# Row scaling of batch 0's later tiles on GpSimd instead of VectorE, in one layer of a hybrid Fourier and retention backbone

**Profiler page.** One profiled execution on the slowest core, in us unless ns is written; L12 is line 12 of the kernel. 1 busy time (PEld: TensorE's weight loads), 2 busy tenths in 40 slices (PEclk: granted clock), 3 DMA queues, 4 the chain that ended last, 5 costly groups with the idle time before them and its releaser, 6 DMA issues.

```text
span 755.8 us, 13633 instructions; the slowest of 8 cores (746.8 to 755.8 us)
## 1 busy us (share of the span) xinstructions
PE 611.7 (81%) x4272; PEld 355.5 (47%) x4272; DVE 406.2 (54%) x929; ACT 407.3 (54%) x779; POOL 108.0 (14%) x301
## 2 busy tenths in 40 slices
PE   0328667979799797799888899989989898778994
PEld 0315444655566454445444455645646455443441
DVE  2034655675766752412466655665766652424876
ACT  6038844473662952554777656284572852643332
POOL 4000021222213130000012121212213121000000
PEclk9999979999999999999999999999999998999998
DMA  8999556069993047530199996003000018440784
GB/s 184 178 205 309 89 69 101 1 90 162 168 158 67 2 65 101 130 68 1 58 219 214 180 137 87 2 1 112 1 2 2 1 22 136 116 62 1 235 294 166
DMA packets 30305, 79.35 MB, mean 105 GB/s; under 512 B 2966, under 2 KB 13462, under 8 KB 30108
## 3 DMA queue, kind: packets, MB, share of 16 engines
q1 hardware_dynamic: 14988, 49.62, 26.1%
q0 software_dynamic: 15248, 28.88, 25.3%
HBM read 77.99 MB, written 25.17 MB: 136 GB/s over the span
## 4 chain that ended last, share of the span: by engine, by line
PE 57%; DVE 12%; DMA 10%; ACT 10%; issue 9%; POOL 1%; DVEq 1%; another core or an unknown queue 0%; SPq 0%; ACTq 0%; POOLq 0%
PE ps L629 14%; PE ps L705 11%; ACT R L890 8%; PE ps L637 6%; DMA R<-w_in 6%; PE ps L510 6%; PE ps L612 4%; DVE R L1092 4%; DMA R<-R 4%; DVE R L1084 3%; DVE R L1089 2%; PE ps L566 2%; PE ps L657 2%; ACT L890 1%; PE ps L647 1%
## 5 line engine op out<-in xcount | busy, mean ns | idle before, releaser
L890 ACT ACTIVATE R<-ps 128x512 bf16<-128x512 f32 (+6 forms) x366 | 217.2, 626 | 289.2 <-PE ps L629 99.8
L629 PE MATMUL ps<-R 128*128 128x384 bf16 x1024 | 188.8, 333 | 24.0 <-DMA R<-w_in 10.5
L629 PEld LDWEIGHTS ps<-R 128*128 128x128 bf16 x1024 | 97.9, 100 | 87.9 <-issue 33.3
L1084 DVE TENSOR_TENSOR R<-R 128x1024 bf16<-128x1024 bf16 (+4 forms) x212 | 111.9, 567 | 23.3 <-ACT R L890 12.4
L1092 DVE SCALAR_TENSOR_TENSOR R<-R,ps 128x128 f32<-128x128 f32 x240 | 83.3, 347 | 76.6 <-PE ps L657 45.1
L705 PE MATMUL ps<-R 128*128 128x512 bf16 x512 | 113.3, 379 | 0.3 <-DVE R L1084 0.3
L475 POOL CAST R<-R 128x128 bf16<-128x128 f32 x240 | 72.5, 303 | 258.3 <-DVE R L1092 258.2
L890 ACT ACTIVATE R<-R 128x512 bf16<-128x512 bf16 (+7 forms) x164 | 96.1, 624 | 6.5 <-DMA R<-x 2.2
L1084 DVE TENSOR_TENSOR R<-ps,R 128x512 bf16<-128x512 f32 (+2 forms) x82 | 50.3, 633 | 57.4 <-PE ps L540 48.2
L705 PEld LDWEIGHTS ps<-R 128*128 128x128 bf16 x512 | 49.4, 98 | 57.6 <-issue 1.3
L890 ACT ACTIVATE R<-ps,R 128x128 bf16<-128x128 f32 (+1 forms) x138 | 56.4, 517 | 24.9 <-DVE R L1092 23.8
(11 more groups left out here) (70 smaller groups left out, 505.7 us busy)
## 6 DMA issues: line engine op xcount, KB each, us to landing
R<-x SPq DMA_DIRECT2D x48, 512.0 KB, 7.1
out<-R POOLq DMA_DIRECT2D x16, 512.0 KB, 9.3
out<-R SPq DMA_DIRECT2D x16, 512.0 KB, 4.1
R<-w_in POOLq DMA_DIRECT2D x6, 1024.0 KB, 18.9
R<-w_ada POOLq DMA_DIRECT2D x8, 512.0 KB, 24.0
R<-w_out POOLq DMA_DIRECT2D x2, 2048.0 KB, 18.6
R<-R SPq DMA_DIRECT2D x64, 64.0 KB
R<-ctx SPq DMA_DIRECT2D x4, 512.0 KB, 14.6
```

The costliest lines, as they stand in the source:

```text
L629: ins = e.matmul(ps[k][:, 0:384], M.hT[:, ic, t * 128:(t + 1) * 128], W(ic, 1024 + h * 512, 1408 + h * 512), start=ic == 0, stop=ic == 7)
L890: return e.activation(out=out, in_=in_, func=func, **kw)
L1084: return e.tensor_tensor(out=out, in0=in0, in1=in1, op=op)
```

**Timings so far.**

| | us |
|---|---|
| median of 3 runs (lowest, highest) | 754.97 (754.52, 755.84) |
| the profiled execution | 758.14 |
| its span, slowest core (core 2) | 755.8 |
| spans of the eight cores | 746.8 to 755.8 |

**Reference program.**

```python
def rms_norm(x, gain):
    xf = x.astype(jnp.float32)
    y = xf * lax.rsqrt(jnp.mean(xf * xf, axis=-1, keepdims=True) + EPS)
    return (y * gain.astype(jnp.float32)).astype(x.dtype)
...
        h_c = modulate(rms_norm(ctx, g_pre[layer]), shift_c, scale_c)
        fc_in, fc_gate, qc, kc, vc, rc_gate = jnp.split(h_c @ w_in[layer], IN_SPLITS, axis=-1)
        ret_c, st_fwd, st_bwd = bidirectional_retention(
            split_heads(qc) * QK_SCALE, split_heads(kc), split_heads(vc),
            decay_logit[layer], zero_state, zero_state)
        h = modulate(rms_norm(x, g_pre[layer]), shift, scale)
        f_in, f_gate, q, k, v, r_gate = jnp.split(h @ w_in[layer], IN_SPLITS, axis=-1)
        q = axial_rotary(split_heads(q), row, col) * QK_SCALE
        k = axial_rotary(split_heads(k), row, col)
        ret, _, _ = bidirectional_retention(q, k, split_heads(v), decay_logit[layer], st_fwd, st_bwd)
        y = jnp.concatenate([fourier_branch(f_in, f_gate, w_fourier[layer]),
                             gated_retention(ret, r_gate, ret_gn_gain[layer])], axis=-1) @ w_out[layer]
        x_next = x + gate * rms_norm(y, g_post[layer])
```

**Change tried.** Tiles 4 to 19 are scaled by GpSimd; VectorE keeps tiles 0 to 3. The reciprocals get a buffer for each of the ten pairs. The weight loads that waited ahead of GpSimd's retention work now stand in its order behind the scaling of tile 11 and of tile 19.

```diff
--- before.py
+++ after.py
@@ -214,6 +214,7 @@
         self.eps = v32(take(4), 1)
         self.ssq, self.sd, self.rs, self.oss, self.osd, self.ors = [[v32(take(8), 2) for _ in range(2)]
                                                                     for _ in range(6)]
+        self.rs0 = [v32(take(8), 2) for _ in range(10)]
         P0 = self.P0 = self.off
         self.WINF = v16(o_WINF, 8 * 1024).rearrange("p (k c) -> p k c", k=8)
         self.WINR = [v16(o_WINR + 8192 * h, 8 * 512).rearrange("p (k c) -> p k c", k=8) for h in range(4)]
@@ -438,12 +439,6 @@
         dma(out=out, in_=in_).then_inc(s.up("const", s.total.get("const", 0), by=16), 16)
 
 
-    q.wait_ge(("xn0", 11))
-    load_head(0, 1)
-    q.wait_ge(("xn0", 19))
-    dma(out=M.WADG, in_=wada_v[:, :, 2048:3072]).then_inc(s.up("wadg", by=16), 16)
-    load_head(0, 2)
-
     def loads(b, h, sd, p):
 
         if b == 0 and (h, sd, p) == (1, 0, 0):
@@ -475,7 +470,20 @@
                 e.tensor_copy(out=M.S[:, sd, to, :], in_=M.st[sd][c % 2]).then_inc(s.up("cast%d" % sd, b, h, to), 1)
             loads(b, h, sd, p)
 
-        retention_order(b, ST=ST)
+        def SCL(u):
+            if u >= 4:
+                q.wait_ge(("rs0", u // 2))
+                q.wait_ge(("xT0", u - 4))
+                e.tensor_scalar(out=M.xn0[u % 4], in0=M.xa[u % 12], scalar1=M.rs0[u // 2][:, u % 2:u % 2 + 1], scalar2=None,
+                                op0=ALU.mult).then_inc(s.up("xn0", u), 1)
+            if u == 11:
+                load_head(0, 1)
+            if u == 19:
+                q.wait_ge(("xn0", 19))
+                dma(out=M.WADG, in_=wada_v[:, :, 2048:3072]).then_inc(s.up("wadg", by=16), 16)
+                load_head(0, 2)
+
+        retention_order(b, SCL=SCL, ST=ST)
         if b == 0:
             q.wait_ge(("xcopy",))
             for t in range(NT):
@@ -1129,13 +1137,13 @@
 
         def RS(k):
             q.wait_ge(("sd0", k))
-            e.reciprocal(out=M.rs[k % 2], in_=M.sd[k % 2]).then_inc(s.up("rs0", k), 1)
+            e.reciprocal(out=M.rs0[k], in_=M.sd[k % 2]).then_inc(s.up("rs0", k), 1)
 
         def SCL(u):
+            if u >= 4:
+                return
             q.wait_ge(("rs0", u // 2))
-            if u >= 4:
-                q.wait_ge(("xT0", u - 4))
-            ts(M.xn0[u % 4], M.xa[u % 12], M.rs[u // 2 % 2][:, u % 2:u % 2 + 1], None, ALU.mult).then_inc(
+            ts(M.xn0[u % 4], M.xa[u % 12], M.rs0[u // 2][:, u % 2:u % 2 + 1], None, ALU.mult).then_inc(
                 s.up("xn0", u), 1)
 
         def ADA():
```

**Outcome.** Slower: a run takes 2.5% more time than it did.

The changed kernel takes 776.67 us (median; 774.88 us at the lowest) against 755.38 us for the kernel before on the same chip. The ratio is 1.0254 (95% interval 1.0226 to 1.0282), so it is slower by 2.5%, 19.2 us of 755.4 us; the forecast was 763.0 us in a range up to 769.0 us. The medians are over all five executions of each kernel; one of the changed kernel's (811.12 us) fell in a slower state of the chip, with a lower granted clock on four cores, and the ratio leaves it out. The profiled execution's slowest core spans 773.2 us, its granted clock averages 0.960 (before 0.973).

The account below looks back on a forecast made before the run. From 53 to about 105 us, TensorE waits on the latency of batch 0's scalings. Five tile pairs at 1.9 + 1.3 + 0.3 + 1.9 + 1.9 (7.3 us) plus 0.7 us clock add 8 us to 755.0: 763.0 us, range 758.8 to 769.0.

Parts of the forecast that it names:

- the 8 us that were forecast: Whole kernel: 7.3 us for five tile pairs and 0.7 us for the clock, on 755.0 us.
- the term for a tile on GpSimd: Normalization of batch 0: scaling 1024 elements on GpSimd takes an estimated 1.7 us, against 0.71 us before.
- the cheap side of that doubt: GpSimd scalings: 300 ns nearly all fixed cost, 0.8 us a tile, paid for by earlier VectorE rotations; kernel 754.8 us.
- the dear side: GpSimd beside VectorE: both engines may hold each other up, which would make the kernel 768 us.
- pattern of which stretches grow: Pairs from 8, 9 on: most of five pairs' delay on the path, 7.3 us; tiles 16 and 17 hide.
- the same slacks: Slack in TensorE's waits taken off the second and third of five pairs, leaving 1.3 and 0.3 us of 1.9.
- Tiles 4 to 7: Start of the GpSimd scalings: ready before their transposes are reached, so they cost nothing.
- The clock: Granted clock, already 0.79 from 95 to 105 us: thinner TensorE work may keep it low longer, 0.7 us.
- VectorE's relief: VectorE during normalization: its freed time is worth at most some tenths of a microsecond.
- The two engines at once: GpSimd and VectorE working together may hold each other up, which would make the kernel 768 us.

**Why the prediction was wrong in size.**

The direction was right and so was the place; the time, 776.7 us against a forecast of 763.0 us, lies outside the range, and the loss is 2.4 times the 8 us that were forecast.

**The main cause.** GpSimd takes 2.84 us to scale a tile that VectorE scales in 0.71 us, and the scaling sits in a loop that TensorE waits for: square and root on ScalarE, reciprocal, two scalings, transposes, eviction, projections, and again ScalarE. A pair of tiles therefore takes 5.7 to 6.5 us instead of 1.42. TensorE waited 6.6 us for scalings before the change and 22.3 us after it, on the same stretch, and the last transposes came 19.85 us later, which the kernel's end shows as 19.2 us. That the length of the scaling alone does this was shown with GpSimd taken out again: with each tile scaled four times on VectorE, 5.59 us of work a pair, the kernel took 2.89% (2.23% to 3.54%) more than before, against 2.54% for the change. That stand-in has 3.8 us of its own at the pair 16, 17, where VectorE's other work queues behind the scalings; its other stretches lost 19.7 us, those of the change 20.7. With all scalings once on VectorE and only the weight loads in their new order it took 1.0003 times the time before.

**The step that failed** is the term for a tile on GpSimd. The forecast said: 98 ns for one element and 300 ns for 128, hence 1.59 ns an element and 1.7 us a tile, 1.9 us more for a pair (3.4 less 1.42 is 2.0; this slip is about half a microsecond over five pairs). The two numbers came from a memset and a cast, and the sum needed a multiplication by a scalar. Measured in the kernel, the cast itself takes 1.01 us for 1024 columns (so the line from a memset to a cast of 128 columns was too steep) and the scaling 2.84 us (the operation is dearer). A pair costs 4.3 us more, and not 1.9. With a plain cast in place of the scaling, the same move of the tiles to GpSimd took 0.9979 times the time before (0.9927 to 1.0030): the loss comes from the price of the operation. Why this form is so dear on GpSimd no run shows. Neither error could be seen in the trace before, which had no such operation; the forecast named only the cheap side of that doubt (0.8 us a tile, 754.8 us) and, on the dear side, only that the two engines might hold each other up. The dear side was the one that came. The Trainium skill bears on this in "GPSIMD Engine Reference", section 3.1: it gives about 2.6 cycles an element for an elementwise operation with two inputs on GpSimd and 1.8 for the best loop, at 1.2 GHz, hence an estimate of 1.5 to 2.2 us for 1024 columns from that page alone. The trace puts the product of two tensors inside that range (1.89 us), though below the 2.2 us of its two-input figure, and the multiplication by a scalar outside it: 2.5 ns a column is 3.0 cycles, above both figures; there the measurement decides.

**What held.** Most of the pattern of which stretches grow. The forecast gave pair 8, 9 its full price, pair 10, 11 and pair 12, 13 less, 14, 15 the full price, 16, 17 nothing (it hides behind the context projection) and 18, 19 the full price: 1.9, 1.3, 0.3, 1.9, 0 and 1.9 us. Measured from reciprocal to reciprocal the losses were 6.4, 3.2, 0.5, 4.6, 0.0 and 4.7 us. With the measured 4.3 us for a pair and the same slacks (0.6 us for 10, 11 and 1.6 us for 12, 13) the forecast's own sum would have been 4.3 + 3.7 + 2.7 + 4.3 + 4.3 = 19.3 us, against 19.4 us measured for these five. That match of the totals is partly luck, as two errors cancel. Pair 8, 9 lost 2.1 us more than so computed: 1.7 us of it is the clock (transposes in 1.01 instead of 0.61 us, and the first half of the projections 1.3 us slower), the rest mostly that its scalings took 6.03 us instead of 5.67. Pairs 12, 13 and 14, 15 together lost 5.1 us and not 7.0. The forecast added the two pairs as if each had its own delay. But GpSimd scaled the four tiles without a gap, in 12.18 us, and only the first 6.45 us are in the chain; tile 15 was ready at 101.37 us, just as TensorE came to it at 101.40 us. So it was pair 12, 13 that was paid for and 14, 15 that hid, the other way round from the forecast. It is a near tie: with transposes of no use put into TensorE's waits, and so the clock back, TensorE waited 1.54 us for tile 15.

**Tiles 4 to 7** were said to cost nothing, as they are ready before their transposes. At 2.84 us each the four took 11.3 us, until 59.2 us, and TensorE waited 1.46 us for tile 7. The slack that the forecast saw was there for 1.7 us a tile and was used up at 2.84: the same error again.

**The clock** had been given 0.7 us. TensorE, starved, fell to 1.2 GHz in part of the stretch: the granted clock was 0.76 from 66 to 80 us and 0.71 from 80 to 95 us, where it had been 1.00, and the 16 matmuls behind pair 8, 9 took 4.60 us instead of 2.76. With transposes of no use in TensorE's waits the granted clock in these windows was 1.00 and 0.89, and the way from the first projection to the last transposes was 67.4 instead of 69.4 us, 2.0 us shorter. The whole kernel gained only about 1.1 us, within the uncertainty. So the clock is a consequence of the waits and a small part of the loss, though more than the 0.7 us of the forecast in this stretch; how much of it is left at the kernel's end stays open.

**VectorE's relief** had been put at some tenths of a microsecond at most. Its busy time fell from 406.2 to 396.9 us, and in the stretch of the normalization its waits for transposes rose from 9.8 to 31.3 us. No run measures the relief by itself; with tiles this dear on GpSimd nothing of it can be seen.

**VectorE's relief** was worth nothing, as forecast. Its busy time fell from 406.2 to 396.9 us, and it spent the difference waiting for transposes.

**The two engines at once** was the forecast's worry on the dear side. It is real but small in this kernel: 16 scalings of 2.84 us would take 45.4 us and took 46.7, so 1.3 us. The stretched ones ran beside VectorE's rotations, which have two inputs in SBUF: the pair 8, 9 took 6.03 us instead of 5.67, and the four rotations beside it 3.00 us instead of the 2.16 us that they took with GpSimd idle. The effect is larger where the scalings themselves run side by side. With only the odd tiles on GpSimd, a tile took 3.34 us there when VectorE's scaling ran beside it, and VectorE's took 1.61 us instead of 0.75 when GpSimd had started first. The Trainium skill, "SBUF — State Buffer", section "Who interferes with whom", has the rule: GpSimd shares a pair of SBUF ports with VectorE's two-port modes, and whichever starts first holds the pair for its whole instruction. The trace agrees in that each engine was held up by the other when it came second. It doesn't show a hold for the whole instruction: VectorE's scaling of 1.61 us began 0.30 us behind GpSimd's and ended 1.18 us ahead of its end (84.24 against 85.42 us), as far as spans on GpSimd can be read so finely.

**What to carry to other kernels.**

Price an operation on another engine by a row of that very operation, form and size, or leave the range open to both sides: on GpSimd 1024 columns from f32 to bf16 took 1.01 us as a cast, 1.89 us as a product of two tensors and 2.84 us as a multiplication by a scalar. Before work is moved from a half-idle engine, ask whether its busy time or its latency is what others wait for; VectorE was busy for half of the span, and what counted was the 1.42 us between a reciprocal and two tiles. Adding up the losses pair by pair, with each wait's slack, gave most of the pattern even where the price was wrong, so it pays to do it first and to insert the price as an unknown. But look again at neighbouring steps once the price is known: when the new engine is still busy with one pair as the next becomes ready, their losses no longer add, here 5.1 us and not 7.0.

**What the runs showed of the hardware that was not expected.**

- A multiplication by a scalar on GpSimd costs 2.5 ns a column from 512 to 1024 columns, and takes 708, 913, 1552 and 2840 ns for 128, 256, 512 and 1024 columns; a constant in place of the factor in SBUF took 2757 ns, 3% less, in the one tile that had it. It is dearer than the product of two tensors with one of them broadcast (1893 ns), though that reads two inputs.
- The same GpSimd scaling takes 2.84 us alone and 3.34 us when a VectorE scaling of 0.75 us has just begun, and a VectorE scaling takes 1.61 us when GpSimd's began 0.3 us earlier. VectorE's two-input rotations took 3.00 us for four beside it instead of 2.16 us.
- Transposes whose results nobody reads held the granted clock at 0.92 to 0.98 from 53 to 122 us on the eight cores, where it had been 0.81 to 0.85.
